# Expert steps of 64 rows in the two column halves of the array

### What does this kernel compute?

```python
def moe_ffn(h, w_router, b_router, w_gate_up, b_gate_up, w_down, b_down):
    logits = h @ w_router + b_router
    top_v, top_i = lax.top_k(logits, 4)             # 4 of 32 experts
    wts = softmax(top_v)
    order = argsort(top_i.reshape(-1)); sizes = bincount(...)
    xs = h[order // 4]                              # 9216 rows, grouped by expert
    gu = lax.ragged_dot(xs, w_gate_up, sizes) + b_gate_up[e_sorted]   # 1024 -> 2048
    gate, up = minimum(gu[:, :1024], 7.0), clip(gu[:, 1024:], -7.0, 7.0)
    act = (up + 1.0) * gate * sigmoid(1.702 * gate)
    out = (lax.ragged_dot(act, w_down, sizes) + b_down[e_sorted]) * wts[order]
    return segment_sum(out, order // 4)
```

### What was edited?

- Each expert is padded to units of 64 rows (at least two units per expert) in place of blocks of 128. The tables of dispatch are spread from blocks to units by one more pair of small matmuls.
- A unit's rows of x are gathered so that partitions 0 to 63 hold the high parts and 64 to 127 the low parts. Each matmul has a stationary operand of 64 columns and writes 64 partitions of PSUM; two such matmuls, for the two halves of the output columns, follow each other, one for partitions 0 to 63 and one for 64 to 127. The transposes are of 64 columns as well.
- The first half of the gate and up weights (w1a) is held twice, the rest once; the ring of raw chunks has 4 places in place of 6.
- The bias is added by VectorE as it reads PSUM; its rows are loaded for each expert.
- A step does the up products of unit B and the down product of unit B - 1.

```diff
-MAX_BLOCKS = TOPK * T // P + E
+U = 64
+MAX_UNITS = TOPK * T // U + 2 * E
+MAX_BLOCKS = MAX_UNITS * U // P
...
-                nc.vector.tensor_scalar(cnt_i[:], cnt_i[:], 7, None, ALU.logical_shift_right)
+                nc.vector.tensor_scalar(cnt_i[:], cnt_i[:], 6, None, ALU.logical_shift_right)
...
-                nc.vector.tensor_scalar(nb[:], nb[:], 1.0, None, ALU.max)
+                nc.vector.tensor_scalar(nb[:], nb[:], 2.0, None, ALU.max)
...
-RING = 6
+RING = 4
...
-        w1h, w1l = sb("e_w1h", [P, 4, KD, 512], F16), sb("e_w1l", [P, 4, KD, 512], F16)
+        w1a_h, w1a_l = sb("e_w1a_h", [P, 2, KD, 2, 512], F16), sb("e_w1a_l", [P, 2, KD, 2, 512], F16)
+        w1b_h, w1b_l = sb("e_w1b_h", [P, KD, 2, 512], F16), sb("e_w1b_l", [P, KD, 2, 512], F16)
...
+            def one(e, nxt, par):
...
+                step(first, e, par, first=True)
+                with eng.If(first + 1 < last):
+                    with eng.Fori(first + 1, last) as B:
+                        step(B, e, par)
+                step(last, e, par, nxt=nxt, final=nxt is None)
...
+                def step(B, e, par, first=False, nxt=None, final=False):
+                    very_first = first and isinstance(e, int) and e == 0
                     if nxt is not None:
+                        split(nxt, 0, 1 - par)
+                        split(nxt, 1, 1 - par)
+                    if first:
+                        dve.wait_ge(bias_in, e * 32 + 32)
+                    dve.wait_ge(g1a, B + 1)
+                    nc.vector.scalar_tensor_tensor(gu[:, 0].rearrange("p g n -> p (g n)"), pg[0][:], DESCALE, bias[:, 0], ALU.mult,
+                                                   ALU.add).then_inc(added_a, 1)
+                    if nxt is not None:
+                        for c in range(2, 5):
+                            split(nxt, c, 1 - par)
+                    dve.wait_ge(g1b, B * 4 + 4)
+                    nc.vector.scalar_tensor_tensor(gu[:, 1].rearrange("p g n -> p (g n)"), pg[1][:], DESCALE, bias[:, 1], ALU.mult,
+                                                   ALU.add).then_inc(added_b, 1)
...
+                    nc.vector.tensor_scalar(gu[:, :, 0], gu[:, :, 0], LIMIT, None, ALU.min).then_inc(gc, 1)
+                    nc.vector.tensor_scalar(gu[:, :, 1], gu[:, :, 1], LIMIT, -LIMIT, ALU.min, ALU.max)
+                    dve.drain()
+                    nc.vector.scalar_tensor_tensor(gu[:, :, 1], gu[:, :, 1], 1.0, gu[:, :, 0], ALU.add, ALU.mult)
+                    dve.drain()
+                    dve.wait_ge(sg_r, B + 1)
+                    nc.vector.scalar_tensor_tensor(a[:], gu[:, :, 1], X_SCALE, sg[:], ALU.mult, ALU.mult).then_inc(a_r, 1)
+                    dve.wait_ge(ah_r, B + 1)
+                    nc.vector.tensor_tensor(ahl[:, 1], a[:].rearrange("p q n -> p (q n)"), ahl[:, 0], ALU.subtract).then_inc(al_r, 1)
+                    dve.drain()
+                    if nxt is not None:
+                        for c in range(5, 8):
+                            split(nxt, c, 1 - par)
+                    if first and not very_first:
+                        for c in range(8, CHUNKS):
+                            split(e, c, par)
...
+                HALF = [slice(U * h, U * h + U) for h in range(2)]
+
+                def x_T(B):
                     pe.wait_ge(x_in, B * 16 + 16)
...
                     for k in range(KD):
...
+                        for h in range(2):
+                            mm = nc.tensor.transpose(px[HALF[h], k], xraw[:, k * P + h * U:k * P + h * U + U], idb[:])
+                    mm.then_inc(tx, 1)
...
+                def products(to, stationary, moving, start, stop):
+
+                    for q, w, on, off in ((0, moving[0], start, False), (1, moving[0], False, False), (0, moving[1], False, stop)):
+                        for h in range(2):
+                            mm = nc.tensor.matmul(to[HALF[h]], stationary(q), w(h), start=on, stop=off)
                     return mm
...
+                def up(to, wh, wl, e, c0, arrive, done):
+                    for k in range(KD):
+                        if arrive and k % 2 == 0:
+                            pe.wait_ge(wl_ready, e * CHUNKS + c0 + k // 2 + 1 + RING)
+                            pe.sem_inc(tick_pe, 1)
+                        mm = products(to, lambda q: xT[:, k, HALF[q]], (lambda h: wh[:, k, h], lambda h: wl[:, k, h]), k == 0, k == KD - 1)
+                        if done is g1b and k % 2:
+                            mm.then_inc(g1b, 1)
...
+                def step(B, e, par, first=False, nxt=None, final=False):
+                    very_first = first and isinstance(e, int) and e == 0
+                    pe.wait_ge(xT_r, B + 1)
+                    if not very_first:
+                        pe.wait_ge(added_a, B)
+                        pe.sem_inc(tick_pe, 1)
+                    up(pg[0][:], w1a_h[:, par], w1a_l[:, par], e, 0, first, g1a)
+                    if not very_first:
+                        act_T(B)
+                    if not final:
+                        x_T(B + 1)
+                    if not very_first:
+                        pe.wait_ge(added_b, B)
+                        pe.sem_inc(tick_pe, 1)
+                    up(pg[1][:], w1b_h, w1b_l, e, 4, first, g1b)
+                    if not very_first:
+                        down(B, e, not first)
```

More of the change, by code:

```diff
@@ L1594, in stage_dispatch @@
         eqb = sb("d_eqb", [P, 2, OHS, MAX_BLOCKS])
-        tab, taz = sb("d_tab", [P, MAX_BLOCKS + 1]), sb("d_taz", [P, MAX_BLOCKS + 1])
+        tab, taz = sb("d_tab", [P, 3, MAX_BLOCKS]), sb("d_taz", [P, MAX_BLOCKS])
+        unit_rows, half = sb("d_unit_rows", [P, 2, P]), sb("d_half", [P, 1])
+        spread, spread_r, spread_p = sb("d_spread", [P, 2, 2, MAX_BLOCKS]), sem("d_spread_r"), sem("d_spread_p")
         TW = 2 * MAX_BLOCKS
@@ L1613, in _ @@
                     sp.dma_start(dst[:], src).then_inc(consts, 16)
-                for dst, src in ((ident, io["ident"]), (bd, io["b_down"])):
+                for dst, src in ((ident, io["ident"]), (bd, io["b_down"]), (unit_rows, io["unit_rows"]), (half, io["half"])):
                     sp.dma_start(dst[:], src).then_inc(bd_in, 16)
@@ L1646, in _ @@
                 mm.then_inc(counted, 1)
-                pe.wait_ge(bd_in, 32)
+                pe.wait_ge(bd_in, 64)
                 for n, (t0, tn) in enumerate(banks):
@@ L1666, in _ @@
                 nc.tensor.matmul(tps[:, 0:TW], zero[:, 0:P], zero[:, 0:TW], start=False, stop=True).then_inc(tab_ready, 1)
+                pe.wait_ge(spread_r, 1)
+                for s in range(2):
+                    mm = nc.tensor.matmul(rps[:, s, 0:3 * MAX_BLOCKS], unit_rows[:, s], tab[:].rearrange("p v b -> p (v b)"), start=True, stop=True)
+                mm.then_inc(spread_p, 1)
             @block.vector
@@ L1682, in _ @@
                     dve.drain()
-                nc.vector.tensor_scalar(base[:], before[:, NT], float(P - 1), None, ALU.add)
+                nc.vector.tensor_scalar(base[:], before[:, NT], float(U - 1), None, ALU.add)
                 dve.drain()
@@ L1701, in _ @@
                 nc.vector.tensor_copy(keep["blocks"][:, 1], nb[:])
+                nc.vector.tensor_scalar(keep["blocks"][:, 2], incl[:], -2.0, None, ALU.add)
                 dve.drain()
-                nc.vector.tensor_scalar(base[:], base[:], float(P), None, ALU.mult)
+                nc.vector.tensor_scalar(base[:], base[:], float(U), None, ALU.mult)
                 dve.drain()
@@ L1777, in stage_experts @@
[L1777 to L1782, removed]
+        bias, idb = sb("e_bias", [P, 2, 512]), sb("e_idb", [P, P], F16)
+        xraw, xT = sb("e_xraw", [P, D], F16), sb("e_xT", [P, KD, P], F16)
+        gu = sb("e_gu", [P, 2, 2, 256])
@@ L1783, in stage_experts @@
+        sg, a = sb("e_sg", [P, 2, 256]), sb("e_a", [P, 2, 256])
+        ahl, aT = sb("e_ahl", [P, 2, 512], F16), sb("e_aT", [P, 2, 4, P], F16)
+        out = sb("e_out", [P, 512])
         tcur, dcur = sb("e_tcur", [P, 1], I32), sb("e_dcur", [P, 1], I32)
-        pg = [ctx.enter_context(nc.psum_tensor(f"e_pg{n}", [P, 512], F32)) for n in range(4)]
-        po = ctx.enter_context(nc.psum_tensor("e_po", [P, D], F32))
-        px = [ctx.enter_context(nc.psum_tensor(f"e_px{n}", [P, 1024], F16)) for n in range(2)]
+        pg = [ctx.enter_context(nc.psum_tensor(f"e_pg{n}", [P, 512], F32)) for n in range(2)]
@@ L1790, in stage_experts @@
         x_in, out_done = sem("e_x_in"), sem("e_out_done")
[L1791 to L1796, removed]
+        g1a, g1b = sem("e_g1a"), sem("e_g1b")
@@ L1798, in stage_experts @@
+        added_a, added_b = sem("e_added_a"), sem("e_added_b")
+        gc, sg_r, a_r, ah_r, al_r = (sem(f"e_{n}") for n in ("gc", "sgr", "ar", "ahr", "alr"))
+        ta, aT_r, tx, xT_r = sem("e_ta"), sem("e_aTr"), sem("e_tx"), sem("e_xTr")
+        g2, g2_used, out_free = sem("e_g2"), sem("e_g2u"), sem("e_out_free")
         tick_p, tick_pe = sem("e_tick_p"), sem("e_tick_pe")
```

(142 more changed lines are left out.)

190 lines of the change are left out of this document (63 added, 127 removed).

### Where does the old version spend its time?

One profiled execution on the slowest core, in us unless ns is written; L12 is line 12 of the kernel. 1 busy time (PEld: TensorE's weight loads), 2 busy tenths in 40 slices (PEclk: granted clock), 3 DMA queues, 4 the chain that ended last, 5 costly groups with the idle time before them and its releaser, 6 DMA issues. The chain is left out here.

```text
span 5387.9 us, 71788 instructions
## 1 busy us (share of the span) xinstructions
PE 4835.9 (90%) x26687; PEld 2637.0 (49%) x26688; DVE 2431.2 (45%) x2867; ACT 1935.2 (36%) x2192; POOL 658.9 (12%) x779
## 2 busy tenths in 40 slices
PE   6899999966565999879999999999999999999992
PEld 5455555446554666434444444444444444444441
DVE  3110000069776555545543435553455535334535
ACT  3221122134411211234443435553455535334432
POOL 1000000046510000001011111100111011111113
PEclk9999999988756999689999999999999999999996
DMA  3211221133254432255542436664466636344526
GB/s 126 74 71 68 76 76 72 63 94 92 78 194 164 153 132 101 93 188 194 189 154 86 164 125 218 216 213 128 136 208 212 217 125 218 125 125 156 186 75 234
DMA packets 245318, 756.65 MB, mean 140 GB/s; under 512 B 36592, under 2 KB 121776, under 8 KB 190928
## 3 DMA queue, kind: packets, MB, share of 16 engines
q1 hardware_dynamic: 204368, 583.45, 29.9%
q0 software_dynamic: 38304, 163.07, 11.1%
q10 hardware_dynamic: 2592, 9.44, 0.4%
HBM read 615.35 MB, written 140.54 MB: 140 GB/s over the span
## 5 line engine op out<-in xcount | busy, mean ns | idle before, releaser
L2024 PE MATMUL e_pg<-e_w1h,e_xT 128*128 128x512 f16 x2752 | 1045.6, 380 | 0.0
L2025 PE MATMUL e_pg<-e_w1h,e_xT 128*128 128x512 f16 x2752 | 1045.3, 380 | 0.0
L2026 PE MATMUL e_pg<-e_w1l,e_xT 128*128 128x512 f16 x2752 | 1045.1, 380 | 0.0
L1959 DVE SCALAR_TENSOR_TENSOR e_w1l<-e_raw,e_w1h 128x2048 f16<-128x2048 f32 x256 | 574.9, 2288 | 277.1 <-ACT e_w1h L1888 277.1
L1965 DVE TENSOR_SCALAR e_gt<-e_pg 128x512 f32<-128x512 f32 x172 | 118.4, 689 | 1066.7 <-PE e_pg L2026 1066.7
L470 PE MATMUL p_acc<-hT_hi,p_wh 128*128 128x512 f16 (+1 forms) x1440 | 516.0, 358 | 12.8 <-DVE p_wl L433 12.8
L2041 PE MATMUL e_po<-e_w2h,e_aT 128*128 128x512 f16 x1376 | 521.5, 379 | 1.2 <-ACT e_aT L1902 1.1
L2043 PE MATMUL e_po<-e_w2l,e_aT 128*128 128x512 f16 x1376 | 521.5, 379 | 0.0
L2042 PE MATMUL e_po<-e_w2h,e_aT 128*128 128x512 f16 x1376 | 521.5, 379 | 0.0
L471 PE MATMUL p_acc<-hT_lo,p_wh 128*128 128x512 f16 (+1 forms) x1440 | 516.0, 358 | 0.0
L472 PE MATMUL p_acc<-hT_hi,p_wl 128*128 128x512 f16 (+1 forms) x1440 | 516.0, 358 | 0.0
(11 more groups left out here) (302 smaller groups left out, 6749.3 us busy)
## 6 DMA issues: line engine op xcount, KB each, us to landing
e_raw<-w_gate_up SPq DMA_DIRECT2D x256, 1024.0 KB, 6.9
e_raw<-w_down SPq DMA_DIRECT2D x128, 1024.0 KB, 6.2
proj<-p_ob POOLq DMA_DIRECT2D x36, 1152.0 KB, 4.7
p_raw<-w_in SPq DMA_DIRECT2D x36, 512.0 KB, 4.1
g_sg<-proj SPq DMA_DIRECT2D x9, 2048.0 KB, 11.3
o_w<-w_ada SPq DMA_DIRECT2D x8, 2048.0 KB, 8.6
n_x<-x SPq DMA_DIRECT2D x18, 512.0 KB, 3.8
s_q<-proj SPq DMA_DIRECT2D x36, 256.0 KB, 3.8
```

What stands on the lines that cost most here:

```text
L1959: nc.vector.scalar_tensor_tensor(w_part(c, False), raw[:, c % RING], W_SCALE, w_part(c, True), ALU.mult, ALU.subtract).then_inc(wl_ready, 1)
L2024: nc.tensor.matmul(pg[n][:], xT[:, k], w1h[:, n, k], start=False, stop=False)
L2025: nc.tensor.matmul(pg[n][:], xT[:, KD + k], w1h[:, n, k], start=False, stop=False)
L2026: mm = nc.tensor.matmul(pg[n][:], xT[:, k], w1l[:, n, k], start=False, stop=(k == KD - 1))
```

### What were the times without the change?

| what | value |
|---|---|
| time, median of 3 runs | 5389.94 us (5387.07 to 5394.98) |
| profiled execution, its own time | 5389.82 us |
| profiled execution, span | 5387.9 us |
| TensorE (PE) busy | 4835.9 us, 90% |
| weight loads (PEld) busy | 2637.0 us, 49% |
| VectorE (DVE) busy | 2431.2 us, 45% |
| ScalarE (ACT) busy | 1935.2 us, 36% |
| GpSimd (POOL) busy | 658.9 us, 12% |

### What was expected?

TensorE was taken to bound the expert stage: 160 units at 2670 to 2870 us against 2960, plus 60 us waits and 20 us pairing, most likely 120 us shorter. Forecast 5270 us, 8 in 10 between 5130 and 5560.

### What happened to the run time?

The edit saved 3.4% of the run time.

The changed kernel takes 5208.23 us (median of four runs, 5198.4 to 5210.61) against 5388.56 us for the kernel before: ratio 0.966, 95% interval 0.9643 to 0.9676, or 180 us less. The profiled execution has a span of 5208.2 us.

What follows compares the result with a forecast made beforehand.

Steps and rivals of the forecast that it cites:

- The sign: Whole kernel: faster than before with chance 0.62, within 0.2% 0.04, slower 0.34.
- less padding: Expert stage: units of 64 rows give about 160 units, which is 80 blocks, against 86 blocks before.
- two half-width matmuls at once: Expert stage: 144 half-width matmuls per unit run side by side as 72 slots of 0.215 us, 15.5 us.
- The strongest rival of the forecast: Expert-stage matmuls or weight loads overlap only partly: 0.25 us per pair, 400 us back, end near 5600 us; no separate chance.
- Another rival: Expert stage: transposes at the slow end and two microseconds more wait per unit give 5500 us; no separate chance.
- The second term: Expert stage on TensorE: the four bias matmuls per block go; the prediction gave them no separate size.
- the step that VectorE does not bound the stage: Expert stage: VectorE's passes and splits take about 52 us of an expert's 85.
- The first miss: Transposes in the expert stage: 32 per unit, 1.2 us if they pair, 2.4 us if instruction issue limits them.
- The second miss: Expert-stage waits: 60 us added at new experts, as w_gate_up's second half and w_down are held once, and 20 us for pairing.
- imperfect pairing: Expert stage: 20 us added in case half-width matmuls do not pair fully.
- its range for a unit: Expert stage: one unit of 64 rows costs 16.7 to 17.9 us plus small gaps.

### Why was the prediction right?

The forecast was 5270 us with a range of 5130 to 5560; measured were 5208 us. The sign, the main mechanism (less padding, two half-width matmuls at once) and the range held. Two terms were mis-sized, in opposite directions, and that the forecast lies only 62 us above the measured time is in part luck: the errors were 143 and 78 us.

The main cause of the measured outcome is less padding. The forecast counted 160 units of 64 rows from half a unit wasted per expert; there are 159, worth 79.5 of the 86 blocks. With each expert padded to whole 128 rows again (172 units) the changed kernel took 5408.9 us, 201 us more than with 159 units, and 20 us more than the kernel before. So without the finer padding the change would have won nothing.

For that, halves must cost half. The forecast put two half-width matmuls into the 0.215 us of one full-width matmul, and the trace shows six of them in 0.65 us. That this is two at once, not a narrow matmul being quick, was shown by sending four of each six to the same half: six then took 0.86 us and the kernel 6003 us. The strongest rival of the forecast, a pair that costs 0.25 us and an end near 5600 us, did not come about. Another rival had a wrong sum: slow transposes and 2 us more wait per unit would come by the forecast's own terms to about 5700 us, not 5500. The Trainium skill, in "TensorEngine Tiling (Array Packing)", section "Key Properties", says that tiles work independently and can run weight loads and matmuls in parallel; the trace agrees, with two weight loads in 0.13 us, inside one slot. Issuing the matmuls half by half in place of alternating cost nothing either (5197.8 us in one run).

The second term was the bias. Taking its four matmuls per block out of the kernel before was worth 71 us (5388.4 to 5317.0), near the 74 us of 344 slots that the forecast dropped from TensorE. VectorE adds it at no visible cost: with VectorE's splits of the weights halved the kernel took 5193 us, only 15 us less, which also bears out the step that VectorE does not bound the stage. (The forecast took 0.69 us for each of its seven passes per unit; two of them take 0.43 us, so its load is a little smaller still.)

The first miss is the transposes. The forecast said 1.2 us per unit if they pair and 2.4 if instruction issue limits them, and took about 1.8. They pair, and 32 of them take 0.90 us. Part of the error was in reading: in the kernel before eight transposes have a merged interval of 0.61 us, but the next matmul starts 0.45 us after the first of them, and the distance of starts is what counts. So 32 transposes cost 1.8 us there, not 2.4. At 0.9 us less per unit this is 143 us too much in the sum.

The second miss is the waits. The forecast put in 60 us at new experts, because the second half of the weights is held once, and 20 us for imperfect pairing. Pairing cost nothing that shows, and the products of the weights that are held once waited 11.5 us in all (4.7 in gate and up, 6.8 in down). Yet the loss in the stage is 158 us, and about 119 of it has another cause than was named: TensorE's own program. The loop body now covers two experts with six steps of 352 matmul and weight-load instructions, 2112 in all. At each of 14 jumps back TensorE sat idle for 5.4 to 6.9 us (84 us) and then ran at half clock for about 5 us (another 2.5 us at the jump that was measured, 35 in all if the rest are like it). With the same work done by a body of 1408 such instructions (the middle and the last step of an expert share one piece of code on TensorE) the waits and the slow stretches vanished, and the kernel took 5091.3 us, 117 us less. So the code was late; the jump alone costs little, as the short loop has one too, at the same place. In the changed kernel the instruction queue moved 195 packets (3.19 MB), in the one with the shorter body 37 (0.61 MB). The Trainium skill, in "Runtime: NRT & Kernel Launch", section "Instruction fetch mechanics", gives TensorE an instruction buffer of 2048 instructions and says that a taken branch whose target lies outside the current two-page window waits for a fetch by DMA. By an estimate from that page's figure 2112 would not fit in the buffer and 1408 would, and the measured times and packets agree. With the two-page window they do not: a jump back over 1408 instructions lies outside the 512 that two pages of that size hold, and yet the shorter body shows neither the waits of 6 us nor packets for them (37 in the whole program, against 30 in the kernel before). Here the measurement decides. What share of the 6 us is due to weight chunks in the same DMA engines was not separated: in all 14 waits the DMA engines were busy at a share of 0.97 to 1.03, and no run had the jump back with idle engines. One other wait, of 3.9 us, came at a share of 0.42, where an expert has only two units and the program jumps forward over the step between its first and last; it looks like late code too, but that isn't shown. With the shorter body it is gone, and the wait that follows is 4.9 us longer (10.2 in place of 5.3), so it cost next to nothing.

The balance of the runs: -201 us (padding), -71 (bias), +117 (late code) are -155 of the measured -180. Of the other 25 us, 10.9 are the earlier start of the stage's first product (2312.1 us against 2323.0), which waits for the low part of one weight chunk in place of four (that wait was 5.3 us in place of 12.0); about 14 are not assigned, and the effects were measured one at a time and need not add up exactly. The overestimate of the transposes (143 us) less the underestimate of the waits (158 less 80), and one unit fewer (16 us), come to 81 us. The forecast's sum for the stage, with the middle of its range for a unit, 160 x 17.3 + 80 = 2848 us, is 77 us above the measured 159 x 17.43 = 2771 us.

### What carries over to other kernels?

When a bound engine works on padded tiles, first count the padding: finer units pay if the array takes two half-width matmuls at once, and then what they gain is the padding alone. Count the instructions of each engine's loop body before a loop is doubled for the sake of double buffers; where two branches do the same on one engine, let them share code on that engine. If the releaser that the trace names writes something the waiting instruction doesn't read, look at what comes round at the same rhythm, here the jump back of the loop and the packets of the instruction queue.

### What did the runs show of the hardware?

- A long loop body of TensorE (2112 matmuls and weight loads) cost 5.4 to 6.9 us at each jump back, with the DMA engines full; with one of 1408 no wait at the jump was longer than 1.7 us.
- After 6 us of idleness TensorE ran for about 5 us at half clock (0.50 granted). In the changed kernel's expert stage the clock was 1.00 over the 5 us behind each wait of 1.0 to 1.9 us, and 0.66 behind the waits of 2.2, 2.3 and 3.9 us.
- The order in which the halves are issued did not matter (5197.8 us in one run against 5208.2): in the trace matmuls of a free half start ahead of ones of the busy half that stand before them in the kernel.
- Transposes of 64 stationary columns by 128 start 0.028 us apart (16 in 0.45 us), each with its own weight load.
